# A transformer kernel in split fp32: the last chunks of the first two tiles behind a norm moved to the end, the third tile in another bank

## What was changed

At five of the ten norms (ffn0, attn1, ffn1, mix2, ffn2) `first_pair` takes the place of `first_tile` and of the call for tile 1. It runs chunks 0 to 6 of tile 0, then chunks 0 to 6 of tile 1, then the last chunk of tile 0, the row sum, and the last chunk of tile 1. Only then does it wait for the eighth chunk's low part. Tile 1 waits for all tiles before tile 0 to be taken. The third tile, t + 2, goes to `turn[:, 0, :]` in place of `lin[:, t % 2, :]`, and waits for t tiles taken in place of t + 1. VectorE reads it from there. The norms attn0, ple0, ple1, ple2 and final are as before.

```diff
+            def first_pair(norm, name, rhs, gained=None, taken=(1, 0)):
+
+                t, w = TILE[name], []
+                gained, n = gained or (q.h_gained, DC * NORM[norm])
+
+                def chunk(u, c, last):
+                    x_hi, x_lo = rhs[c]
+                    hi, lo = (p_[:, c * P:(c + 1) * P] for p_ in w[u])
+                    pe.matmul(lin[:, (t + u) % 2, :], hi, x_hi, start=c == 0, stop=False)
+                    pe.matmul(lin[:, (t + u) % 2, :], hi, x_lo, start=False, stop=False)
+                    return pe.matmul(lin[:, (t + u) % 2, :], lo, x_hi, start=False, stop=last)
+
+                for u in range(2):
+                    w.append(weights(name, u))
+                    wait(pe, q.tile_taken, t - taken[u])
+                    for c in range(DC - 1):
+                        if u == 0:
+                            pe.wait_ge(gained, n + c + 1)
+                        chunk(u, c, False)
+                pe.wait_ge(gained, n + DC)
+                chunk(0, DC - 1, True).then_inc(q.tile_done, 1)
+                norm_sums(norm)
+                chunk(1, DC - 1, True).then_inc(q.tile_done, 1)
+
+            def third_tile(name, rhs):
+
+                t = TILE[name]
+                tile(t + 2, 0, weights(name, 2), 0, rhs, taken=t, bank=turn)
+
...
-                        tile(t + 2 * i, t % 2, w, 0, rhs[u])
+                        if norm and i == 1 and u == 0:
+                            third_tile(name, rhs[u])
+                        else:
+                            tile(t + 2 * i, t % 2, w, 0, rhs[u])
                 assert PER[name] == (1, 1)
                 if norm:
-                    first_tile(norm, name, rhs[0])
-                if norm or not first:
+                    first_pair(norm, name, rhs[0])
+                elif not first:
                     turn_(0, (1,))
...
-                        first_tile("attn1", name, rhs, (q.h_gained2, 0), taken=3)
-                    else:
+                        first_pair("attn1", name, rhs, (q.h_gained2, 0), taken=(3, 1))
+                    elif t == TILE["b_dkv"] + 2:
+                        third_tile(name, rhs)
+                    elif t > TILE["b_dkv"] + 2:
...
-                    first_tile("mix2", "c_in", mix, taken=3)
-                else:
+                    first_pair("mix2", "c_in", mix, taken=(3, 1))
+                elif j == 2:
+                    third_tile("c_in", mix)
+                elif j > 2:
...
-                        ve.tensor_tensor(f_u[:, k, 2:S + 2], lin[:, (t0 + k) % 2, :], r[:, :], ALU.mult)\
-                            .then_inc(q.tile_taken, 1)
+                        bank = turn[:, 0, :] if (i, k) == (0, 2) else lin[:, (t0 + k) % 2, :]
+                        ve.tensor_tensor(f_u[:, k, 2:S + 2], bank, r[:, :], ALU.mult).then_inc(q.tile_taken, 1)
```

## The program it belongs to

```python
def rms_norm(x, gain):
    y = xf * lax.rsqrt(jnp.mean(xf * xf, axis=-1, keepdims=True) + RMS_EPS)
    return (y * gain).astype(x.dtype)
...
    h = h + mix
    h = h + conv_gated_ffn(rms_norm(h, ffn_norm[i]), ffn_w_in[i], ...)
    h = h + per_layer_embedding(h, p[i], ple_norm[i], ple_w_proj[i], ple_w_gate[i])
```

## Baseline

| | us |
|---|---|
| median of 3 executions | 2247.43 |
| lowest and highest | 2239.24, 2249.46 |
| the profiled execution, its own time | 2244.81 |
| its span | 2243.1 |
| TensorE busy | 2190.5 (98%) |
| VectorE busy | 1267.0 (56%) |
| ScalarE busy | 939.3 (42%) |
| GpSimd busy | 817.2 (36%) |

### Profiler output for the unedited kernel

How to read it: one execution, slowest core, us unless ns; L and a number is a source line. 1 busy time by engine, 2 the same in 40 slices (tenths; PEclk the granted TensorE clock), 3 DMA queues, 4 the chain that set the end, 5 groups by cost and what they waited for, 6 DMA issues and landing times.

```text
span 2243.1 us, 25847 instructions
## 1 busy us (share of the span) xinstructions
PE 2190.5 (98%) x9992; PEld 1712.5 (76%) x9992; DVE 1267.0 (56%) x2181; ACT 939.3 (42%) x1544; POOL 817.2 (36%) x320
## 2 busy tenths in 40 slices
PE   7999999999999999999999999999998999999998
PEld 4777688888887667768888888887774588888887
DVE  5876665554247688773655562276957643333224
ACT  5666543433233566653333332232227632222224
POOL 3222344444444222113444444434320144444432
PEclk9999999999999999999999999999999999999999
DMA  8121323333222111102333332344310033333222
GB/s 279 57 66 43 95 93 103 94 95 112 91 95 79 69 48 38 43 29 94 94 94 101 97 108 91 101 138 147 113 57 20 29 94 99 98 94 112 91 98 85
DMA packets 58793, 200.99 MB, mean 90 GB/s; under 512 B 6608, under 2 KB 10208, under 8 KB 58672
## 3 DMA queue, kind: packets, MB, share of 16 engines
q1 hardware_dynamic: 56816, 196.78, 27.5%
q10 hardware_dynamic: 1856, 2.57, 0.4%
HBM read 197.19 MB, written 7.38 MB: 91 GB/s over the span
## 4 chain that ended last, share of the span: by engine, by line
PE 85%; DVE 9%; DMA 2%; ACT 2%; issue 1%; SPq 1%; POOL 0%; DVEq 0%; ACTq 0%
PE lin L522 24%; PE lin L523 23%; PE lin L524 23%; DVE arena L1678 2%; PE obank L834 1%; PE scores L812 1%; PE turn L638 1%; PE scores L816 1%; PE lin L556 1%; DMA a_bias_by_distance<-a_bias_rows 1%; PE obank L715 1%; PE lin L557 1%; PE lin L558 1%; PE scores L1029 1%; PE scores L672 1%
## 5 line engine op out<-in xcount | busy, mean ns | idle before, releaser
L2463 POOL TENSOR_TENSOR w_lo<-slots,w_hi 128x1024 fp32r<-128x1024 f32 (+4 forms) x314 | 814.1, 2595 | 1401.6 <-ACT w_hi L1953 1390.8
L1953 ACT ACTIVATE w_hi<-slots 128x1024 fp32r<-128x1024 f32 (+4 forms) x314 | 349.2, 1112 | 605.3 <-DMA slots<-in_w_ffn_in 278.3
L522 PE MATMUL lin<-g_hi,w_hi 128*128 128x512 f32 x1408 | 552.5, 392 | 0.0
L524 PE MATMUL lin<-g_hi,w_lo 128*128 128x512 f32 x1408 | 548.0, 389 | 0.0
L523 PE MATMUL lin<-g_lo,w_hi 128*128 128x512 f32 x1408 | 547.9, 389 | 0.0
L522 PEld LDWEIGHTS lin<-g_hi,w_hi 128*128 128x128 f32 x1408 | 264.3, 188 | 63.0 <-issue 7.6
L523 PEld LDWEIGHTS lin<-g_lo,w_hi 128*128 128x128 f32 x1408 | 264.3, 188 | 56.0 <-issue 1.7
L524 PEld LDWEIGHTS lin<-g_hi,w_lo 128*128 128x128 f32 x1408 | 264.3, 188 | 54.9
L1214 DVE TENSOR_TENSOR h<-lin,h 128x512 f32<-128x512 f32 x72 | 49.7, 691 | 307.1 <-PE lin L524 297.9
L522 PE MATMUL lin<-f_hi,w_hi 128*128 128x512 f32 x528 | 205.4, 389 | 0.0
L523 PE MATMUL lin<-f_lo,w_hi 128*128 128x512 f32 x528 | 205.4, 389 | 0.0
(11 more groups left out here) (459 smaller groups left out, 3493.9 us busy)
## 6 DMA issues: line engine op xcount, KB each, us to landing
slots<-in_w_ffn_in SPq DMA_DIRECT2D x132, 512.0 KB, 3.5
slots<-in_w_ffn_out SPq DMA_DIRECT2D x48, 704.0 KB, 4.0
slots<-in_w_ple SPq DMA_DIRECT2D x24, 640.0 KB, 3.8
slots<-in_w_a_qkv SPq DMA_DIRECT2D x24, 512.0 KB, 3.6
slots<-in_w_c_in SPq DMA_DIRECT2D x23, 512.0 KB, 3.5
slots<-in_w_b_wo SPq DMA_DIRECT2D x16, 512.0 KB, 3.5
slots<-in_w_b_pair SPq DMA_DIRECT2D x8, 768.0 KB, 4.1
slots<-in_w_a_wo SPq DMA_DIRECT2D x16, 256.0 KB, 2.6
```

What stands on the lines that cost most here:

```text
L522: pe.matmul(bank[:, parity, :], hi, x_hi, start=k == 0, stop=False)
L524: mm = pe.matmul(bank[:, parity, :], lo, x_hi, start=False, stop=k == len(rhs) - 1)
L1953: ac.activation(w_hi[:, slot, at_], slots[:, slot, at_], ACT.Copy).then_inc(q.hi_made, 1)
L2463: po.tensor_tensor(w_lo[:, slot, at_], slots[:, slot, at_], w_hi[:, slot, at_].bitcast(F32), ALU.subtract).then_inc(q.weights_split, 1)
```

## Forecast, written ahead of the run

TensorE, busy 2190.5 of 2243.1 us, was taken as the bound. Losses of 13.2 (three ffn), 4.8 (attn1), 0.7 (mix2) and 7.0 us (clock) summed to 25.7, on 2244.8 us: forecast 2271 us, range 2257 to 2278.

## Timing with the edit

The edit cost 1.2% of the run time.

| | before | after |
|---|---|---|
| median of 4 executions, us | 2247.55 | 2273.03 |
| lowest and highest, us | 2239.24, 2249.46 | 2271.58, 2274.96 |
| profiled execution, span, us | 2243.1 | 2269.8 |
| TensorE's granted clock over the span | 0.997 | 0.991 |

The changed kernel is slower: the ratio of the times is 1.0118, with a 95% interval from 1.0104 to 1.0131. That is 25.5 us by the medians and 26.7 us by the two spans. The forecast was 2271 us, 1.05% slower.

What follows compares the result with a forecast made beforehand.

Steps and rivals of the forecast that it cites:

- What bounds it: TensorE bounds the kernel; behind the five row sums the third tile's weights, ordered after the logarithm, come 5.8 us later.
- ffn0, ffn1, ffn2: At these three norms the third tile starts later by 4.4 us each, 13.2 us lost in all.
- attn1: At this norm TensorE already waited for the low half, so the row sum's whole shift counts: 4.8 us lost.
- mix2: At this norm the change hides the wait for the last chunk, yet the third tile starts 0.7 us later.
- The clock after a stop: Slow products behind the new TensorE stop at each of five norms: 1.4 us a place, 7.0 us; bounds 0 and 2.8.
- The third bank: Putting the third tile in `turn` frees it from tile 0's eviction, already covered: nothing to gain.
- the ring: SyncE loads tile 3's weights 4.77 us later, but TensorE reaches tile 3 4.4 us later or more: nothing.
- tile 1's weights: Asked for 0.7 us and a row sum earlier at the five norms; beyond mix2 they are already there.
- Rival 1: The stops at the five norms do not slow the clock: 2263.5 or 2266 us, still slower; chance 0.18.
- Rival 2: Hidden waits at mix2 and attn1 count, third-tile halves not hanging on row sum: 2239.6 us; chance 0.08 with the new-bank rival.
- Rival 4: Later waits absorb some of attn1's shift (2265 us) or slowness lasts twice as long (2278); chance 0.09, half either side.

Runs made afterwards that it cites:

- e1: The changed kernel with ScalarE making the third tile's high half ahead of the logarithm at all five norms; 2252.05 us, ratio 1.0026 to the kernel before.
- e4: The changed kernel with the third tile back in its `lin` bank at all five norms; 2274.09 us, ratio 1.0118 to the kernel before.
- e3: The changed kernel with 18 extra products between row sum and tile 1's last chunk at all five norms; 2268.4 us, ratio 1.0102 to the kernel before.
- e6: The kernel before with the change at mix2 only; 2251.4 us, ratio 1.0023 to the kernel before.
- e7: The kernel before with the change and e1's moved ScalarE line, both at mix2 only; 2245.99 us, ratio 1.0002 to the kernel before.
- e9: The kernel before with e1's moved ScalarE line at mix2 only, no interleaving; 2245.4 us, ratio 0.999 to the kernel before.
- e5: The changed kernel with four chunks of tile 1 instead of seven ahead of the row sum; 2258.15 us, ratio 1.0064 to the kernel before.
- e10: e8 with the third tile back in its `lin` bank; 2243.4 us, ratio 0.9971 to the kernel before.
- e8: e7 with four chunks of tile 1 instead of seven ahead of mix2's row sum; 2242.14 us, ratio 0.9982 to the kernel before.
- e11: The changed kernel with four chunks ahead of the row sum and e1's moved line, at all five norms; 2246.73 us, ratio 0.9988 to the kernel before.

## Review

### Why the prediction was right

*What bounds it.* Shown. Tile 2's low half is where it was relative to the row sum (5.88 us at ffn1, predicted 5.95), and the row sum is 4.77 us later relative to the work ahead. e1 moves one operation of ScalarE and the wait is gone; e4 moves the bank and nothing changes.

*ffn0, ffn1, ffn2.* 4.77 + 5.88 - 6.31 = 4.3 us each, predicted 4.4. e3 gives 4.5 without the clock.

*attn1.* 4.77 + 7.75 - 7.66 = 4.9 us, predicted 4.8; the stop is 6.03 us, predicted 6. That PE does not wait for a chunk at attn1, the premise of "the whole shift counts", holds for traces of the short kind alone: in e6, e7 and e9 it waits 2.1 to 2.4 us, and the changed kernel's trace, of that kind, shows ACT's wait 1.4 us longer and not 4.8. In e4, of the short kind, it is 4.8 longer (7.69 us).

*mix2.* The row sum starts 1.68 us later behind ple1's than before (61.64 against 59.96), predicted 1.74; the third tile 0.44 us later, predicted 0.7. With the slow products the fourth tile is 3.0 us late. By ffn2's row sum these 3.0 us and 0.8 more are taken back: the last product of mix2's linear map is only 0.8 us late. A wait of 1.88 us in the mixer of before (L925, for DVE's `low`) is not there after. In e6's trace, with the same change at mix2, the loss there is likewise 0.0 by ffn2's row sum; in e4's, with only the bank different, it is 6.7. So this taking back differs between executions; what decides it is open.

*The clock after a stop: the step that was mis-sized.* The prediction took 1.4 us a place, from seven slow products behind 2 us of idle, and 7.0 in all. The longer stops were followed by up to 13 slow products. Against 0.227 us a product they cost about 2.4, 1.9, 2.7, 2.4 and 1.5 us (ffn0, attn1, ffn1, mix2, ffn2), 10.9 in all. The upper bound of 2.8 a place, "if slowness lasts twice as long", was slightly nearer than the value I took. The row that the value came from was itself not a constant: the same 2.02 us stop was followed by no slow product in e7 and e9. The Trainium skill ("TensorE: Matmul & The Clock Gate", section "HAM oscillation") says that a wait between bursts of matmuls puts the array back to half clock. The trace agrees at all five stops, though at ffn2 the half clock comes only after three normal products. e5's four stops of 2.1 us, shorter than the waits of 3 to 5 us in the page's example, were followed by no slow product.

So the sum was 25.7 us and the span grew by 26.7, by errors of opposite sign: 3.9 us too little for the clock, and 3.8 us taken back behind mix2 that I had put down to nobody. Besides, the two traces are of different kinds at attn1. That the sum lies so near owes something to luck; that the sign, the five stops and the loss at the three ffn were right does not.

*The third bank, the ring, tile 1's weights.* Nothing each, as predicted; the bank by e4 and e10, the ring by the windows above, where each third tile is released by POOL and none by a transfer. Tile 1's weights, too, were there in time: the 1.5 us at L572 above is the first product of ffn0's tile 0, which waited 0.95 us for its low half before the change as well, and ffn0's row sum starts 4.98 us later where 4.77 were predicted.

*The rivals.* Rival 1 (no slow clock) fell with the 0.63 us rows and e3. Rival 2 (hidden waits count) was wrong of this kernel, but e7 and e8 are rival 2 made true: with tile 2's halves not behind the row sum, mix2's third tile starts 3.9 us earlier, where 3.8 had been worked out. It did not come true at attn1, where DVE sets the end. Rival 4 holds in part: some loss was absorbed in this trace, but behind mix2 and not, as far as the traces can tell, at attn1.

### What to carry to other kernels

Before work is put ahead of a reduction, list what every other engine has standing behind that reduction in its own order: here one copy of ScalarE, whose input had long been there, turned a hidden chain of 5.9 us into a stop at five places. Interleave only where the trace shows a wait (one norm of five here, and attn1 in some executions), move the blocked copy first, and put no more ahead than the wait is long: four chunks were better than seven in each pair of kernels that differ in it (after and e5, e7 and e8, e1 and e11). A stop can cost more than its length: add what the products behind it lose, as a range (0 to 3.0 us here), since one row does not fix it. And before a loss is put down to a place, see in other traces how much that place differs by itself: 0.01 us behind the ffn norms here, 6 us at attn1.

### What the hardware did that I had not expected

The stops of 4.0 to 6.0 us were followed by 7 to 14 products at 0.43 us, and at ffn2 the first three behind the stop were still at 0.23. The longest did not cost most: 9 slow products behind attn1's 6.03 us, 13 behind ffn1's 4.17. The stops of 2.09 to 2.14 us in e5 were followed by none. The one of 2.02 us in the first attention was followed by slow products in eleven of the thirteen traces, from the first or second product on in some and from the fourth or fifth in others, and by none in e7 and e9. So the length of a stop alone does not decide it, and no run tells what does.

At attn1 one `g_hi` of DVE took 2.56 us in e11 and 2.62 in e1 instead of 0.48, each time while POOL made a low half of 2.87 and 2.37 us, and each ended 0.3 us behind it; in the kernel before one `g_hi` and the `g_lo` behind it took 2.60 and 2.77 us beside POOL's two. So such an operation of DVE ends only when POOL's instruction has. The Trainium skill ("SBUF", section "Terms") says that the two engines share a pair of ports that is held for a whole instruction while the other is blocked; the trace agrees. So making a low half earlier, as e1 and e11 do, moves this block to another place of DVE's order: in e1 one `g_hi` was blocked ahead of the row sum and one behind it, in the kernel before both blocked operations stood behind it.
